# Fourteen stops per group of elementwise work instead of 24, and another order of the weight stream behind the last chain

### What is the reference?

```python
def reference(x, mem, ...):                       # x (1, 512, 2048), mem (1, 256, 2048), one layer
    xn = rms_norm(h, norm_mix)
    proj = xn @ w_in                              # columns of three groups of heads: A, B, C
    y_a = chunk_band_attention(a_q, a_k, a_v, ...)          # own chunk of 64 and 8 before it
    y_b = rwkv7_time_mix(b_r, b_k, b_v, b_w, b_a, b_g, ...)  # state over all positions, per head
    y_c = sliding_sink_attention(c_q, c_k, c_v, ...)
    h = h + concatenate([y_a, y_b, y_c]) @ w_out

    xn, mn = rms_norm(h, norm_x), rms_norm(mem, norm_mem)
    q, k, v = xn @ x_wq, mn @ x_wk, mn @ x_wv     # 4 heads of 128, 256 memory tokens
    h = h + softmax(q @ k.T * 128 ** -0.5) @ v @ x_wo

    h = h + square(relu(rms_norm(h, norm_mlp) @ mlp_w1)) @ mlp_w2   # 2048 -> 8192 -> 2048
    return rms_norm(h, norm_final)
```

### What does the change do?

Before the last chain stage the small work stands in 14 stops instead of 24 positions. A stop may hold two chain steps, one ahead of and one behind the elementwise matmuls (`CHAIN_FIRST`, `CHAIN_SECOND`), and `STEPS_BEHIND` tells how many of the 32 products follow each stop. The elementwise work of VectorE and ScalarE is gathered in the same way; two 64-column products are masked in one instruction instead of two. Stage 9 keeps 24 positions. Behind it the stream is reordered: 4 units of W_out, one X_wk unit, the other 12 of W_out (those of the recurrence first), two X_wk units, the 4 query units, the last X_wk unit and the 4 X_wv units. The memory units now stand between the norm, the query's turn, the scores, the softmax and the output of the cross attention. The variance matmul of the group norm is moved ahead of W_out, and ScalarE and VectorE do the group norm ahead of most of attention A. All units, bytes and large matmuls are the same in number.

```diff
-POSITIONS = 24
+THIRDS = 3 * 8
...
-WO_ORDER = list(range(12, 16)) + list(range(0, 12))
+WO_ORDER = list(range(12, 16)) + list(range(4, 12)) + list(range(0, 4))
 K_WO = OWN_UNITS
-K_MEMK = K_WO + 4
-K_MEMV = K_MEMK + 4
-K_WOA = K_MEMV + 4
-K_XQ = K_WOA + 12
-K_XO = K_XQ + 4
+K_WOB = K_WO + 5
+K_WO_END = K_WOB + 12
+K_XQ = K_WO_END + 2
+K_MEMK = (K_WO + 4, K_WO_END, K_WO_END + 1, K_XQ + 4)
+K_MEMV = K_XQ + 5
+K_XO = K_MEMV + 4
...
+CHAIN_FIRST = (0, 2, 4, 6, 8, 10, 12, 13, 15, 17, 19, 20, 22, 23)
+CHAIN_SECOND = (1, 3, 5, 7, 9, 11, None, 14, 16, 18, None, 21, None, None)
+STEPS_BEHIND = (4, 9, 2, 2, 1, 2, 1, 2, 1, 2, 1, 2, 1, 2)
+SPLITS_AT = ((2,), (3, 4), (5,), (), (6,), (), (7,), (), (), (8,), (), (), (9,), ())
+
+
+def stops(t):
+
+    if t < T_LAST_CHAIN:
+        return [(p, CHAIN_FIRST[p], CHAIN_SECOND[p], SPLITS_AT[p], sum(STEPS_BEHIND[:p]), sum(STEPS_BEHIND[:p + 1]))
+                for p in range(len(CHAIN_FIRST))]
+    return [(p, p, None, (p // 3 + SPL - 1,) if p % 3 == 2 else (), p * 32 // THIRDS, (p + 1) * 32 // THIRDS)
+            for p in range(THIRDS)]
...
                     dve.wait_ge(s["in_evac"], 2 * q + 2)
                     for dst, src in zip((kk_, vv), pad):
                         V.tensor_tensor(dst[:, :], src[:, 0:SEQ], src[:, 1:], ALU.subtract)
-                if p == 1:
                     dve.drain()
                     for i, (dst, src) in enumerate(zip((kk_, vv), pad)):
                         last = V.scalar_tensor_tensor(dst[:, :], dst[:, :], prm_col(MU_K + i, q), src[:, 1:],
                                                       ALU.mult, ALU.add)
                     last.then_inc(s["shifted"], 1)
-                if p == 2:
                     dve.wait_ge(s["zw_ev"], q + 1)
                     V.tensor_scalar(sg[:, :], sg[:, :], 0.5, 0.5, ALU.mult, ALU.add)
                     dve.wait_ge(s["za_ev"], q + 1)
                     V.tensor_scalar(aa[:, :], aa[:, :], 0.5, 0.5, ALU.mult, ALU.add)
-                if p == 3:
+                if p == 1:
                     dve.drain()
                     V.tensor_tensor_scan(cs[:, :], rm[:, :], sg[:, :], 0.0, ALU.mult, ALU.add).then_inc(s["cum_ready"], 1)
                     V.tensor_scalar(kp[:, :], aa[:, :], ka_col, prm2_col(ONE_MINUS_KA, q), ALU.mult, ALU.add)
-                if p == 4:
+                    V.scalar_tensor_tensor(aa[:, :], kk_[:, :], kk_col, aa[:, :], ALU.mult, ALU.mult)
                     dve.wait_ge(s["ss_mm"], q + 1)
                     V.tensor_scalar(inv_ss[:, par, :], ps[:, 5, 0:NC], 1e-24, None, ALU.max)
-                if p == 5:
+                    dve.wait_ge(s["g_ready"], 2 * (q + 1))
+                    dve.drain()
+                    V.scalar_tensor_tensor(chunks(aT[par]), chunks(kk_), prm2_col(MINUS_KK, q), g_pad[:, :, 0:L],
+                                           ALU.mult, ALU.mult).then_inc(s["ab_ready"], 1)
+                    V.tensor_tensor(aa[:, :], aa[:, :], g_inv[:, :], ALU.mult).then_inc(s["bt_ready"], 1)
                     dve.drain()
                     V.reciprocal(inv_ss[:, par, :], inv_ss[:, par, :]).then_inc(s["ss_ready"], 1)
+                if p == 2:
                     V.tensor_tensor(kp[:, :], kp[:, :], kk_[:, :], ALU.mult)
-                if p == 6:
-                    dve.wait_ge(s["g_ready"], 2 * (q + 1))
                     dve.drain()
                     V.tensor_tensor(kk_dec[:, :], kp[:, :], g_inv[:, :], ALU.mult).then_inc(s["kt_ready"], 1)
                     V.tensor_tensor(rT[par][:, :], r_own[:, q, :], g_pad[:, NC - 1, 1:], ALU.mult)
                     V.tensor_copy(k_own[:, q, :], kp[:, T0:])
                     V.tensor_copy(v_own[:, q, :], vv[:, T0:])
                     V.tensor_copy(g_last[:, par, :], g_pad[:, :, L:].rearrange("p c o -> p (c o)")).then_inc(s["rt_ready"], 1)
-                if p == 8:
-                    V.scalar_tensor_tensor(chunks(aT[par]), chunks(kk_), prm2_col(MINUS_KK, q), g_pad[:, :, 0:L],
-                                           ALU.mult, ALU.mult).then_inc(s["ab_ready"], 1)
...
-                if p == 3:
+                if p == 1:
                     pe.wait_ge(s["shifted"], q + 1)
                     if q:
                         pe.wait_ge(s["xT_ev"], q)
@@ -1506,46 +1535,41 @@
                     for c in range(NC):
                         last = both(ps[:, 5, c:c + 1], T1[:, part(c)], ones[:, 0:1], True, True)
                     last.then_inc(s["ss_mm"], 1)
-                if p == 9:
+                if p == 2:
+                    pe.wait_ge(s["ab_ready"], q + 1)
+                    pe.wait_ge(s["bt_ready"], q + 1)
+                    grams(5, aa, aT[par]).then_inc(s["mabT_mm"], 1)
+                if p == 3:
                     pe.wait_ge(s["kt_ready"], q + 1)
                     pe.wait_ge(s["vtok_ev"], q + 1)
                     to_tokens(3, kk_dec).then_inc(s["ktok_mm"], 1)
-                if p == 10:
-                    pe.wait_ge(s["ab_ready"], q + 1)
                     grams(4, kk_dec, aT[par]).then_inc(s["mak_mm"], 1)
-                if p == 11:
-                    pe.wait_ge(s["rt_ready"], q + 1)
-                    pe.wait_ge(s["za_ev"], q + 1)
-                    both(ps[:, 5, 0:L], kk_dec[:, OWN_PART], rT[par], True, True).then_inc(s["mrk_mm"], 1)
-                if p == 12:
-                    pe.wait_ge(s["bt_ready"], q + 1)
-                    pe.wait_ge(s["mak_ev"], q + 1)
-                    pe.wait_ge(s["mrk_ev"], q + 1)
-                    grams(5, aa, aT[par]).then_inc(s["mabT_mm"], 1)
-                if p == 13:
                     pe.wait_ge(s["ktok_ev"], q + 1)
                     to_tokens(3, aa).then_inc(s["btok_mm"], 1)
-                if p >= 14 and p % 2 == 0:
-                    lv = (p - 14) // 2
+                lv, of_x = divmod(p - LEVEL_AT, 2)
+                if lv >= 0 and not of_x:
                     if lv == 0:
-                        pe.wait_ge(s["btok_ev"], q + 1)
-                        both(ps[:, 3, 0:L], aa[:, OWN_PART], rT[par], True, True).then_inc(s["mrb_mm"], 1)
                         pe.wait_ge(s["inv_init"], q + 1)
+                        pe.wait_ge(s["mak_ev"], q + 1)
                     else:
                         pe.wait_ge(s["x_ev"], X_PER_PAIR * q + lv)
                     (level_t if lv < len(LEVELS) else corner_t)(4).then_inc(s["t_mm"], 1)
-                if p >= 15 and p % 2 == 1:
-                    lv = (p - 15) // 2
+                    if lv == 0:
+                        pe.wait_ge(s["btok_ev"], q + 1)
+                        pe.wait_ge(s["rt_ready"], q + 1)
+                        both(ps[:, 3, 0:L], kk_dec[:, OWN_PART], rT[par], True, True)
+                        both(ps[:, 3, L:2 * L], aa[:, OWN_PART], rT[par], True, True).then_inc(s["mr_mm"], 1)
+                if lv >= 0 and of_x:
                     pe.wait_ge(s["t_ev"], T_PER_PAIR * q + lv + 1)
                     pe.wait_ge(s["turned"], T_PER_PAIR * q + lv + 1)
                     if lv < len(LEVELS):
                         level_x(5).then_inc(s["x_mm"], 1)
                     else:
-                        pe.wait_ge(s["mrb_ev"], q + 1)
...
-            for t in range(A_TILES):
+                    if end == 32:
+                        for m in range(2):
+                            evacuate_tile(t, m)
+
+            for t in range(2):
                 attention_max(t)
-            for t in range(A_TILES):
-                attention_divide(t)
             dve.wait_ge(s["var_sqrt"], 1)
             V.reciprocal(own_sq, own_sq)
+            for t in range(2, A_TILES):
+                attention_max(t)
             dve.drain()
             V.tensor_tensor(flat(y_all), flat(y_all), own_sq, ALU.mult)
             dve.drain()
             V.tensor_tensor(flat(y_all), flat(y_all), flat(gate), ALU.mult)
             dve.drain()
             V.tensor_tensor(yT[:, 4:12, :], y_all[:, :, :], v_own[:, :, :], ALU.add).then_inc(s["y_done"], 1)
-
...
+            for t in range(2):
+                attention_scores(t)
+            pe.wait_ge(s["ysq_ready"], 1)
+            mm(bank(BANK_VAR), mean2[:, :], own_sq, start=True, stop=True).then_inc(s["fin_mm"], 1)
+            pe.wait_ge(s["u_ev"], NC * PAIRS)
+            pe.wait_ge(s["in_evac"], 2 * PAIRS + 2)
+            mixed_out(0)
+            for t in range(2, 4):
+                attention_scores(t)
+            for i in range(1, 4):
+                mixed_out(i)
+            pe.wait_ge(s["in_evac"], 2 * PAIRS + 4)
+            mem_unit(K_MEMK[0], 0, BANKS_MEMK)
+            pe.wait_ge(s["y_done"], 1)
+            for t in range(4):
+                attention_turn(t)
+                mixed_out(4 + t)
+            for i in range(8, 12):
+                mixed_out(i)
+            attention_out()
+            pe.wait_ge(s["o_ev"], 2)
+            for i in range(12, KT):
+                mixed_out(i)
+            mem_unit(K_MEMK[1], 1, BANKS_MEMK)
+            turn_h(0, (3, 7))
```

(184 more changed lines are left out.)

73 lines of the change are left out of this document (36 added, 37 removed).

### What did one profiled run look like?

How to read it: one execution, slowest core, us unless ns; L and a number is a source line. 1 busy time by engine, 2 the same in 40 slices (tenths; PEclk the granted TensorE clock), 3 DMA queues, 4 the chain that set the end, 5 groups by cost and what they waited for, 6 DMA issues and landing times.

```text
span 1073.0 us, 23430 instructions; the slowest of 8 cores (1063.5 to 1073.0 us)
## 1 busy us (share of the span) xinstructions
PE 954.3 (89%) x10592; PEld 525.2 (49%) x10592; DVE 357.5 (33%) x734; ACT 214.6 (20%) x484; POOL 44.6 (4%) x104
## 2 busy tenths in 40 slices
PE   7999999999999999999999999799987766666664
PEld 6875567666777777676764543433322111111111
DVE  3777455645575656656444001110000000000001
ACT  4521122323343343424223000200000000000000
POOL 7420000000000000000000000000000000000000
PEclk8999999999999999999999999888888899999998
DMA  6769941111111111112189958999999999999995
GB/s 190 246 190 306 341 157 53 51 35 49 42 42 50 44 42 51 42 46 87 42 268 341 337 191 264 342 344 328 343 345 339 333 344 345 323 345 346 325 346 203
DMA packets 43747, 226.90 MB, mean 211 GB/s; under 512 B 5136, under 2 KB 6160, under 8 KB 20352
## 3 DMA queue, kind: packets, MB, share of 16 engines
q1 hardware_dynamic: 42368, 219.70, 61.8%
q0 software_dynamic: 1136, 5.68, 1.7%
q10 hardware_dynamic: 144, 0.03, 0.0%
HBM read 224.87 MB, written 0.52 MB: 210 GB/s over the span
## 4 chain that ended last, share of the span: by engine, by line
PE 68%; DMA 26%; DVE 3%; issue 1%; ACT 1%; DVEq 1%; SPq 0%; ACTq 0%
DMA ring_b<-in_w_stream 12%; PE ps L1220 12%; PE ps L1226 9%; PE ps L1222 8%; PE ps L1221 8%; DMA ring_a<-in_w_stream 7%; PE ps L1585 6%; DMA ring_c<-in_w_stream 6%; PE ps L1731 5%; PE ps L1597 5%; PE ps L1452 2%; PE ps L1460 2%; PE ps L1288 1%; PE ps L1279 1%; PE ps L1270 1%; PE ps L1496 1%
## 5 line engine op out<-in xcount | busy, mean ns | idle before, releaser
L1220 PE MATMUL ps<-act_hi,w_hi 128*128 128x512 f32 x336 | 157.5, 469 | 4.1 <-DVE w_lo L804 4.1
L1222 PE MATMUL ps<-act_hi,w_lo 128*128 128x512 f32 x336 | 134.1, 399 | 0.0
L1221 PE MATMUL ps<-act_lo,w_hi 128*128 128x512 f32 x336 | 133.9, 399 | 0.0
L1206 DVE TENSOR_TENSOR relu_ff<-relu_ff 128x512 f32<-128x512 f32 x8 | 5.5, 692 | 308.6 <-ACT relu_ff L790 308.6
L804 DVE TENSOR_TENSOR w_lo<-w_raw,w_hi 128x512 fp32r<-128x512 f32 (+1 forms) x104 | 69.0, 669 | 81.2 <-ACT w_hi L585 81.1
L1220 PEld LDWEIGHTS ps<-act_hi,w_hi 128*128 128x128 f32 x336 | 63.5, 189 | 33.3 <-issue 11.8
L585 ACT ACTIVATE w_hi<-w_raw 128x512 fp32r<-128x512 f32 (+1 forms) x104 | 63.4, 610 | 77.7 <-PE ps L1222 73.3
L1585 PE MATMUL ps<-ring_b,ff_turned 128*64 128x512 f32 x208 | 54.7, 654 | 20.6 <-DMA ring_b<-in_w_stream 19.9
L1222 PEld LDWEIGHTS ps<-act_hi,w_lo 128*128 128x128 f32 x336 | 64.1, 191 | 15.2
L1731 PE MATMUL ps<-ring_b,h_turned 128*64 128x512 f32 x216 | 56.0, 654 | 16.4 <-DMA ring_b<-in_w_stream 16.4
L1585 PE MATMUL ps<-ring_c,ff_turned 128*64 128x512 f32 x192 | 48.8, 633 | 23.6 <-DMA ring_c<-in_w_stream 21.6
(11 more groups left out here) (335 smaller groups left out, 1280.6 us busy)
## 6 DMA issues: line engine op xcount, KB each, us to landing
ring_b<-in_w_stream SPq DMA_DIRECT2D x69, 1024.0 KB, 32.6
ring_c<-in_w_stream SPq DMA_DIRECT2D x61, 1024.0 KB, 32.7
ring_a<-in_w_stream SPq DMA_DIRECT2D x50, 1024.0 KB, 19.8
w_raw<-in_w_split SPq DMA_DIRECT2D x96, 256.0 KB, 2.7
x_t<-in_x_turned SPq DMA_DIRECT2D x8, 512.0 KB, 6.8
ring_a<-in_mem_turned POOLq DMA_DIRECT2D x1, 2048.0 KB, 9.6
w_raw<-in_w_lora SPq DMA_DIRECT2D x8, 128.0 KB, 6.8
ring_a<-in_a_bias POOLq DMA_DIRECT2D x1, 1024.0 KB, 6.4
```

The costliest lines, as they stand in the source:

```text
L1220: mm(dst, a_hi, b_hi, start=start, stop=False)
L1221: mm(dst, a_hi, b_lo, start=False, stop=False)
L1222: return mm(dst, a_lo, b_hi, start=False, stop=stop)
```

### How long did it take before?

| | |
|---|---|
| median of 3 runs | 1072.36 us (1071.37 to 1075.11) |
| profiled execution, its own time | 1074.73 us |
| its span, slowest of 8 cores | 1073.0 us (cores 1063.5 to 1073.0) |
| PE busy, TensorE matmuls | 954.3 us (89%), x10592 |
| PEld busy, weight loads | 525.2 us (49%) |
| DVE busy | 357.5 us (33%) |
| ACT busy | 214.6 us (20%) |
| HBM read | 224.87 MB |

### Did it help?

The edit saved 1.3% of the run time.

The changed kernel takes 1059.57 us, median of 8 runs, against 1072.92 us before: ratio 0.9874, 95% interval 0.9859 to 0.9889, 13.5 us faster. Forecast were 1048 us with a range of 1037 to 1063; the gain is a little over half of what was forecast.

The account below looks back on a forecast made before the run. TensorE was taken as the limit through stages 1 to 9, the weight stream from about 660 us on. From 1072 us, 9 us for the stages and 15 us for the tail were subtracted: 1048 us, range 1037 to 1063.

Parts of the forecast that it names:

- Behind the last chain: Tail behind the last chain: with W_out first, slots are freed faster than the stream fills them; 15 us gained.
- The 3 us: Tail: unit 43 of the stream still waits for attention A, which was to end some 3 us later.
- The 18 us: Tail: stream lost in two 20 us stretches at 181 and 193 GB/s against 344, 9.5 + 8.8 us.
- The stages: Seven stages with chain and elementwise work: ten fewer interruptions each, less new waiting, net 9 us gained.
- The saving: Seven stages: ten fewer interruptions each, about 0.21 us apiece, remove about 15 us of pure TensorE time.
- the new waits: Stages: two chain steps in one stop and several handoffs per stop cost 0.5 to 1 us of waiting per stage.
- arrives at the end in full: Stages to end of kernel: the stream's start waits for the stages, so their net 9 us shortens the whole time.
- The rival named: Stages and tail: VectorE waits over 2 us per stage, later attention A cancels stream gain; about 1080 us; slower: 0.05.

### Why was the prediction right in its range and wrong in its split?

**The main cause.** The weights come in units of 1 MB through a ring of 19 slots, and a slot is filled again when TensorE has used it. The kernel became 13.5 us faster because the 12 later units of W_out (the output projection) now stand ahead of seven of the eight memory units (the projections of the memory tokens). A memory unit holds TensorE for 7.0 us and a unit of W_out for 1.75 us, while the stream brings one in about 3.05 us. Before, the slow units came first with the ring full, and between 620 and 660 us the stream moved 181 and 193 GB/s on the slowest core; now it moves 348 and 344. With the new order alone, and the stages as before, the kernel took 1058.12 us against 1073.21: 15.1 us. With all later memory units in one block behind W_out it took 1064.16 us, against 1059.57 of the changed kernel, so most of it is the order and 4.6 us the placing of memory units into the steps of the cross attention. The order comes with an earlier group norm of the recurrence's output, which W_out needs; what that does by itself is not shown.

**Behind the last chain: 15 us forecast, 15.1 measured.** This step held, in its cause and its size. It was worked out as 18 us of stream lost in two windows, less 3 for a later end of attention A, whose output holds back one unit of the stream. The 3 us were wrong: the matmuls of that output end only 0.8 us later, counted from the last product of the recurrence (573.9 to 613.0 us before, 577.8 to 617.7 after), and the stream shows no pause there. The 18 us were those of one core. Read on all eight, the loss in the two windows was 14.9 to 18.3 us, 16.7 in the mean, and with the new order alone the time behind the last product of the recurrence fell by 14.1 to 18.5 us, 16.1 in the mean. So two errors of about a microsecond or two set each other off, and the exact hit is luck.

**The stages: 9 us forecast, none measured.** This step failed. While TensorE projects one pair of heads in a run of large products, small work interrupts it; the change left ten of these interruptions out of each stage. The saving was put at 15 us (0.21 us each, seven stages), and the new waits at 0.5 to 1 us per stage. The saving is real: with a single operation moved on ScalarE, so that its second weight split of a stop comes behind its elementwise work, the kernel took 1039.21 us, and the stretch of the stages on one core 403.5 us against 423.3 before: 19.8 us, of which 3.5 us are a wait for the inverse matrix `inv` that the 24 positions had and the stops do not, and that the forecast did not count. The new waiting was mis-sized. It was 2.06 us per stage, 16.3 us in all, in a place that the forecast did not name: not a handoff inside a stop, but the low half of a weight unit, which VectorE makes only after elementwise work that waits for exponentials, which ScalarE makes only after a split that waits for TensorE itself. To this came the clock, which the forecast did not count: four falls per core, nearly all behind one of these waits, 6.7 us of TensorE's work per core. With the 14 stops alone, and everything behind the last chain as before, the kernel was 0.47% slower than before (interval 0.20% to 0.75%). That what the stages save arrives at the end in full did hold: the moved operation took 22.0 us off the stages of one core and 21 us off the time.

**The sum.** 1072 - 9 - 15 = 1048 was forecast, 1059.57 measured. The range reached 1063 and held it. The rival named was that dense stops would make TensorE wait over 2 us per stage and that the later output of attention A would take back the stream's gain. The first part came true; the second did not, and so the time stayed on the faster side.

### What carries over to other kernels?

When work of one engine is gathered into fewer and denser stops, list in each stop which operations wait for the slow party, and put them last on every engine: here one split, which waited for TensorE, stood ahead of two exponentials that did not need TensorE's next products, and ate a saving of some 20 us. A ring that runs ahead should first meet the consumers that free slots faster than the stream fills them, and the slow ones afterwards; compare each unit's time on the engine (7.0 and 1.75 us per MB) with the stream's (3.05). And a short wait of a busy TensorE may cost more than its length: count the granted clock in the windows behind it.

### What did the runs show of the hardware?

- Small matmuls set into a run of 128x512 products cost about 0.21 us beside their own time: the last product before them takes 0.33 us to the next start instead of 0.23, and the first behind them lasts 0.50 us instead of 0.39. Sparing ten such interruptions a stage, with the new wait taken away, took 15.4 us off six stages on one core, 2.6 us a stage; 0.4 us of that is the wait for `inv`, and the rest is 0.21 us for each of the ten.
- A wait of 2.06 us (1.89 us the first) in the midst of dense products was followed, in 31 of 64 cases on eight cores, by a fall of the granted clock from 2.4 to 1.2 GHz that cost about 1.7 us; on core 0 it was every other wait. The same program without the waits had no falls in its stages on seven of eight cores. A few falls stood behind shorter idle stretches, of 1.12 to 1.71 us.
- With the same bytes and the same large matmuls, the order behind the last chain moved the time by 15.1 us.
